# The FFN down projection in two pairs of column blocks with alternating chunks, eleven of 44 units per layer with seven tile products

## The edit

The four column blocks of the down projection become two pairs. In a pair the chunks alternate: chunk u of the first block, then chunk u of the second, which together are a unit of eight tile products. Of the 22 units of the first pair six (4, 7, ..., 19), and of the second five (5, 8, ..., 17), use seven tile products. Other than for gate and up, the activation tiles differ from unit to unit, so each such unit's combinations are made anew by VectorE (`mix_hidden`), copied by ScalarE (`high_mix`) and split by VectorE (`low_mix`). The weight sums lie in the upper half of the FFN's input `hT_hi` and `hT_lo`, which is no longer needed there. What the sums give is added to the residual stream in `collect`. The last four units of the second pair go block by block, so that its first block ends four chunks earlier. Gate and up keep their seven-product units.

```diff
...
+class Plan:
+    def __init__(self, units, sevens=(), tail=0):
+        self.units, self.sevens = units, sevens
+        self.seq = [(u, g) for u in range(units - tail) for g in range(2)]
+        self.seq += [(u, g) for g in range(2) for u in range(units - tail, units)]
+        self.first = tuple(2 * u for u in sevens)
+        self.second = tuple(2 * u + 1 for u in sevens)
+        self.after = tuple(2 * u + 2 for u in sevens)
+GATE_UP, GATE_UP_LAST = Plan(IN_CHUNKS, (3, 6)), Plan(IN_CHUNKS)
+GATE_UP_PARTS = tuple(u // 2 for u in GATE_UP.sevens)
 PAIR_CHUNKS = 2 * IN_CHUNKS
-SEVEN_UNITS = (3, 6)
...
+TAIL_UNITS = 4
+DOWN = (Plan(DOWN_CHUNKS, (4, 7, 10, 13, 16, 19)), Plan(DOWN_CHUNKS, (5, 8, 11, 14, 17), TAIL_UNITS))
+MIX_MAKE, MIX_HIGH, MIX_LOW = 6, 5, 4
+GATE_UP_HIGH, GATE_UP_LOW = (1, 6), (2, 7)
+DOWN_NEXT = 7
+DOWN_DONE = 2 * DOWN_CHUNKS - TAIL_UNITS
+DOWN_DONE_T = DOWN_DONE + 2
...
+        guest.enter_context(nc.sbuf_tensor("kept_h", [P, KT + KT // 2, SEQ], F32))
+        down_raw = guest.enter_context(nc.sbuf_tensor("down_raw", [P, 4, BLOCK], F32))
+        guest.close()
         hT_hi = sb("hT_hi", [P, KT, SEQ], F32R)
...
+        gate_up_sums = (sum_hi, sum_lo, sum_raw)
+        down_sums = tuple(h[:, KT // 2:KT, :].rearrange("p (s a) q -> p s (a q)", a=2) for h in (hT_hi, hT_lo)) + (down_raw,)
...
-                for b in range(QT):
-                    load_block(ffn_w_down[layer], b, range(DOWN_CHUNKS))
+                for half, plan in enumerate(DOWN):
+                    for u, g in plan.seq:
+                        load_block(ffn_w_down[layer], 2 * half + g, [u])
...
-            def run_pair(pair, previous, banks, layer=None, seven=True):
+            def run_pair(pair, plan, side_T, weights, banks, events, fresh=False, end=False):
                 adds, sums = pair_banks(pair, *banks)
                 wait(pe, y0_copied, tally.at("partial"))
                 wait(pe, partial_made, tally.at("partial"))
                 t_banks[0] = sums[2]
...
+                for c, (u, g) in enumerate(plan.seq):
+                    for event in events.get(c, ()):
+                        after(*event)
+                    if c in plan.first:
+                        i = plan.first.index(c)
+                        if i == 0:
+                            pe.wait_ge(T_free, tally.at("t"))
+                        if fresh:
+                            tally.add("mix")
+                            pe.wait_ge(mixes_split, tally.at("mix"))
+                        seven_first(side_T, u, adds, sums, i == 0, i == len(plan.sevens) - 1)
+                    elif c in plan.second:
+                        i = plan.second.index(c)
+                        seven_second(side_T, u, i % 2, weights, adds, sums, i == 0, i == len(plan.sevens) - 1)
+                        if i == len(plan.sevens) - 1:
+                            tally.add("partial")
                     else:
-                        product(stream_T, (adds[c % 2], adds[2 + c % 2]), c // 2, range(IN_CHUNKS), c < 2, c >= PAIR_CHUNKS - 2)
-                if seven:
-                    tally.add("partial")
+                        product(side_T, (adds[g], adds[2 + g]), u, range(plan.units), u == 0, u == plan.units - 1,
+                                token_first=(end and c == len(plan.seq) - 1))
...
-                run_pair(PAIRS - 2, ("hidden", 0), banks)
-                run_pair(PAIRS - 1, ("hidden", 0), banks, seven=False)
+                run_pair(PAIRS - 2, GATE_UP, stream_T, gate_up_sums, banks, hidden)
+                run_pair(PAIRS - 1, GATE_UP_LAST, stream_T, None, banks, hidden)
+                run_pair(PAIRS, DOWN[0], hidden_T, down_sums, banks, hidden, fresh=True)
+                if layer == 0:
+                    events = {HOOK: [("stream", 0)], DOWN_NEXT: [("stream", 1)],
+                              DOWN_DONE_T: [("collected", 0), ("stream", 2)]}
+                else:
+                    events = {DOWN_NEXT: [("final", 1)]}
+                run_pair(PAIRS + 1, DOWN[1], hidden_T, down_sums, banks, events, fresh=True, end=(layer == 1))
                 parity[0] ^= 1
-                previous = [("hidden", 0)]
-                for j in range(QT):
-                    run_block(previous, hidden_T, DOWN_CHUNKS, (DOWN_CHUNKS - 2,) if j == 0 else (),
-                              end=(layer == 1 and j == QT - 1))
-                    previous = [("stream" if layer == 0 else "final", j)]
+                previous = [("stream", QT - 1)]
...
+            def high_mix(place):
+                tally.add("mix")
+                act.wait_ge(mixes_made, tally.at("mix"))
+                nc.scalar.activation(mix_hi[:, place], mix_raw[:, place], ACT.Copy).then_inc(mixes_hi, 1)
...
+            def mix_hidden(i, u):
+                place, part = i % 2, slice(u * CHUNK_KT, (u + 1) * CHUNK_KT)
+                mixes = mix_raw[:, place, :, :]
+                wait(dve, sums_used, tally.at("seven", -1 if i else 0))
+                whole = partial[:, 2 * TOK - 1, :].rearrange("p (a q) -> p a q", a=CHUNK_KT)
+                link(nc.vector.tensor_tensor(whole, aT_hi[:, part, :].bitcast(F32), aT_lo[:, part, :].bitcast(F32), ALU.add))
+                (a11, a21), (a12, a22) = ((whole[:, a, 0:P], whole[:, a, P:2 * P]) for a in range(CHUNK_KT))
+                link(nc.vector.tensor_tensor(mixes[:, 0, :], a22, a21, ALU.add))
+                link(nc.vector.tensor_tensor(mixes[:, 1, :], mixes[:, 0, :], a12, ALU.subtract))
+                nc.vector.tensor_tensor(mixes[:, 3, :], a11, mixes[:, 1, :], ALU.subtract)
+                nc.vector.tensor_tensor(mixes[:, 2, :], a12, a22, ALU.subtract).then_inc(mixes_made, 1)
+            def low_mix(place):
+                tally.add("mix")
+                dve.wait_ge(mixes_hi, tally.at("mix"))
+                nc.vector.tensor_tensor(mix_lo[:, place], mix_raw[:, place], mix_hi[:, place].bitcast(F32),
+                                        ALU.subtract).then_inc(mixes_split, 1)
...
+                if half is not None:
+                    dve.wait_ge(partial_made, tally.at("partial"))
+                    for t in range(TOK):
+                        for g in range(2):
+                            x = x_res[:, t, columns(2 * half + g)]
+                            last = nc.vector.tensor_tensor(x, x, partial[:, 2 * t + g, :], ALU.add)
+                    link(last)
...
+            def run_pair(pair, plan, weights, banks, events, mixes=None, half=None, end=False):
                 sums = pair_banks(pair, *banks)[1]
...
+                for c in range(len(plan.seq)):
                     ahead = c + AHEAD
-                    if seven and ahead in SEVEN_FIRST:
-                        sum_weights()
-                    if seven and ahead in SEVEN_AFTER:
-                        low_sums()
-                    splits(1, 1 if seven and ahead in SEVEN_SECOND else CHUNK_KT)
-                    if c == 0:
-                        if hidden is None:
-                            stage1a(*previous)
-                        else:
-                            take_pair(pair_banks(pair - 1, *banks)[0], layer)
-                    if c in MIX_LOW and hidden is None:
-                        place = MIX_LOW.index(c)
-                        dve.wait_ge(mixes_hi, len(SEVEN_UNITS) * layer + place + 1)
-                        nc.vector.tensor_tensor(mix_lo[:, place], mix_raw[:, place], mix_hi[:, place].bitcast(F32),
-                                                ALU.subtract).then_inc(mixes_split, 1)
-                    if c == HOOK:
-                        t_banks[0] = sums[2]
-                        stage2(*previous, hidden)
-                        t_banks[0] = T_BANKS
-                    if seven and c == COLLECT:
-                        collect(sums)
+                    if ahead in plan.first:
+                        sum_weights(weights)
+                    if ahead in plan.after:
+                        low_sums(weights)
+                    if not end or ahead < len(plan.seq):
+                        splits(1, 1 if ahead in plan.second else CHUNK_KT)
+                    for event in events.get(c, ()):
+                        event()
+                    if half is not None and c + MIX_MAKE in plan.first:
+                        i = plan.first.index(c + MIX_MAKE)
+                        mix_hidden(i, plan.sevens[i])
+                    if mixes is not None and c in mixes:
+                        low_mix(mixes.index(c) % 2)
+                    if plan.sevens and c == plan.after[-1]:
+                        collect(sums, half)
...
+                mixes = [tuple(c - MIX_LOW for c in plan.first) for plan in DOWN]
+                events = hidden_events(PAIRS, slice(FT - HPB, FT))
+                events[0] = [take_last]
+                run_pair(PAIRS, DOWN[0], down_sums, banks, events, mixes[0], half=0)
+                first_adds = pair_banks(PAIRS, *banks)[0]
```

(164 more changed lines are left out.)

82 lines of the change are left out of this document (33 added, 49 removed).

## What the kernel has to compute

```python
def swiglu(h, w_gate, w_up, w_down):
    return (jax.nn.silu(h @ w_gate) * (h @ w_up)) @ w_down      # w_down: (5632, 2048)
...
        x = x + jnp.concatenate([tok, cross], axis=-1) @ w_out
        x = x + swiglu(rms_norm(x, norm_ffn_g[i]), ffn_w_gate[i], ffn_w_up[i], ffn_w_down[i])
```

## The kernel as it stood

| what | value |
|---|---|
| median of 3 runs | 2392.85 us (2392.84 to 2393.2) |
| profiled execution, its own time | 2392.74 us |
| its span | 2391.0 us |
| TensorE (PE) busy | 2383.5 us, 100% of the span, 10718 matmuls |
| VectorE (DVE) busy | 1520.7 us, 64% |
| ScalarE (ACT) busy | 1168.9 us, 49% |
| chain that ended last | PE 98%, DVE 1%, ACT 1% |
| granted TensorE clock | 1.00 |
| VectorE busy in 1900 to 2000 us (gate and up, layer 1) | 79.11 us of 100 |
| VectorE busy in 2120 to 2240 us (down, layer 1) | 55.24 us of 120 |
| ScalarE busy in 2120 to 2240 us | 47.64 us of 120 |

### One profiled run, no edit

The page is one execution under the profiler, slowest core; times in us unless marked ns, Lnnn a source line. Parts: engine busy times, 40 slices in busy tenths (PEclk is TensorE's granted clock), DMA queues, the critical chain, the costliest instruction groups (busy, mean ns, idle before and its releaser), DMA issues.

```text
span 2391.0 us, 29141 instructions
## 1 busy us (share of the span) xinstructions
PE 2383.5 (100%) x10718; PEld 1929.3 (81%) x10718; DVE 1520.7 (64%) x1825; ACT 1168.9 (49%) x1469; POOL 55.9 (2%) x60
## 2 busy tenths in 40 slices
PE   9999999999999999999999999999999999999999
PEld 7888888887888888888888888887888888888887
DVE  6655666656877777754444546656877777854443
ACT  6645555555555554444443454445555555443333
POOL 1000110000000000000000000000000000000000
PEclk9999999999999999999999999999999999999999
DMA  7665555545655655655556755555655556555664
GB/s 251 199 192 155 159 164 162 163 163 176 200 187 194 192 178 191 194 185 186 180 188 187 236 159 174 166 178 169 202 185 197 189 185 200 189 181 185 197 196 144
DMA packets 230679, 440.99 MB, mean 184 GB/s; under 512 B 14637, under 2 KB 18866, under 8 KB 230322
## 3 DMA queue, kind: packets, MB, share of 16 engines
q1 hardware_dynamic: 224274, 430.01, 57.2%
q10 hardware_dynamic: 6304, 9.61, 1.2%
HBM read 437.45 MB, written 2.12 MB: 184 GB/s over the span
## 4 chain that ended last, share of the span: by engine, by line
PE 98%; DVE 1%; ACT 1%; DMA 0%; issue 0%; POOL 0%; ACTq 0%; DVEq 0%; POOLq 0%
PE bank L530 28%; PE bank L529 28%; PE bank L528 28%; PE bank L620 3%; PE bank L621 3%; PE bank L622 3%; PE bank L550 2%; PE bank L734 1%; PE bank L759 0%; DVE w_lo L1303 0%; PE bank L596 0%; PE bank L708 0%; PE bank L683 0%; PE bank L746 0%; DMA raw<-in_mem_w_kv_dram 0%; DVE aT_lo L1409 0%
## 5 line engine op out<-in xcount | busy, mean ns | idle before, releaser
L1303 DVE TENSOR_TENSOR w_lo<-raw,w_hi 128x1024 fp32r<-128x1024 f32 (+1 forms) x816 | 968.1, 1197 | 735.2 <-ACT w_hi L904 732.1
L904 ACT ACTIVATE w_hi<-raw 128x1024 fp32r<-128x1024 f32 (+1 forms) x816 | 843.7, 1038 | 1088.0 <-PE bank L530 1064.8
L528 PE MATMUL bank<-w_hi,hT_hi 128*128 128x512 f32 x1792 | 713.5, 398 | 0.0
L530 PE MATMUL bank<-w_hi,hT_lo 128*128 128x512 f32 x1792 | 711.9, 397 | 0.0
L529 PE MATMUL bank<-w_lo,hT_hi 128*128 128x512 f32 x1792 | 707.7, 395 | 0.0
L530 PE MATMUL bank<-w_hi,aT_lo 128*128 128x512 f32 x1152 | 458.7, 398 | 0.0
L528 PE MATMUL bank<-w_hi,aT_hi 128*128 128x512 f32 x1152 | 456.3, 396 | 0.8 <-DVE w_lo L1303 0.8
L529 PE MATMUL bank<-w_lo,aT_hi 128*128 128x512 f32 x1152 | 454.1, 394 | 0.0
L529 PEld LDWEIGHTS bank<-w_lo,hT_hi 128*128 128x128 f32 x1792 | 336.7, 188 | 80.7
L528 PEld LDWEIGHTS bank<-w_hi,hT_hi 128*128 128x128 f32 x1792 | 336.6, 188 | 79.1
L530 PEld LDWEIGHTS bank<-w_hi,hT_lo 128*128 128x128 f32 x1792 | 336.5, 188 | 79.0
(11 more groups left out here) (150 smaller groups left out, 1345.1 us busy)
## 6 DMA issues: line engine op xcount, KB each, us to landing
raw<-in_ffn_w_gate_dram SPq DMA_DIRECT2D x176, 512.0 KB, 3.8
raw<-in_ffn_w_up_dram SPq DMA_DIRECT2D x176, 512.0 KB, 4.5
raw<-in_ffn_w_down_dram SPq DMA_DIRECT2D x176, 512.0 KB, 4.1
raw<-in_a_w_in_dram SPq DMA_DIRECT2D x104, 512.0 KB, 3.8
raw<-in_b_w_in_dram SPq DMA_DIRECT2D x72, 512.0 KB, 3.7
raw<-in_a_w_out_dram SPq DMA_DIRECT2D x40, 512.0 KB, 3.9
raw<-in_b_w_out_dram SPq DMA_DIRECT2D x40, 512.0 KB, 3.8
raw<-in_mem_w_kv_dram SPq DMA_DIRECT2D x32, 512.0 KB, 4.8
```

Of the source, the lines that this page charges most:

```text
L528: nc.tensor.matmul(o, hi[:, k, rows], w_hi[:, slot, a, :], start=(first and a == 0), stop=False)
L530: last = nc.tensor.matmul(o, lo[:, k, rows], w_hi[:, slot, a, :], start=False, stop=(last_one and a == CHUNK_KT - 1))
L904: nc.scalar.activation(w_hi[:, slot, 0:tiles], raw[:, slot, 0:tiles], ACT.Copy).then_inc(hi_ready, 1)
L1303: nc.vector.tensor_tensor(w_lo[:, slot, 0:tiles], raw[:, slot, 0:tiles], w_hi[:, slot, 0:tiles].bitcast(F32), ALU.subtract).then_inc(chunk ...
```

## Timing with the edit

New time over old: 0.9935, so faster.

The kernel after takes 2377.36 us (median of 4 runs, 2377.26 to 2377.5), against 2392.87 us (2392.84 to 2393.2) before: 15.51 us less, a ratio of 0.9935 with a 95% interval of 0.9918 to 0.9952.

A forecast was written before the change was run, and what follows sets the result against it. TensorE was taken to bound the kernel: 2392.85 us less 15.4 us for 66 removed matmuls plus 0.5 us for new waits gave 2377.9 us, range 2376.6 to 2381.5, with VectorE's added work expected to fit.

The forecast's parts named there:

- allowance for new waits: 0.5 us added for new TensorE waits, mostly where layer 0's transposes meet the first seven-product units of the second pair.
- price of a matmul: Down projection: ScalarE's copies come each 2.80 us per 12-matmul chunk, so 0.233 us a matmul, 15.4 us for 66.
- VectorE's round: Down projection, three units: VectorE's work 14.2 us, at most 15.8, of TensorE's 16.1; fits with 0.5 to 1 us for links, turns.
- The prediction's rival: VectorE's round with links is 16.8 us or more; 22 units wait 0.7 us each, giving 2393 us; within 0.2% had 0.04.

## Review

### Why the prediction was right

The prediction took TensorE as the bound throughout and VectorE's added work as one that fits, and came to 2377.9 us. The measured time is 2377.36 us. Its mechanism held; one small term, an allowance for new waits, did not.

**The cause.** The kernel is faster by 15.5 us because TensorE makes 66 matmuls fewer while it sets the pace throughout. Leaving out the same 66 matmuls in the kernel before, with nothing put in their place, gave 15.3 us (2377.63 us). Keeping the pairs of column blocks and the alternating chunks with all eight tile products gave nothing (2393.14 us against 2392.91). The two together leave 0.2 us, no more than the runs of one kernel differ among themselves, for another cause to explain.

**The price of a matmul, right.** The prediction priced a matmul at 0.233 us, read from the step between two of ScalarE's copies that each wait for TensorE: 2.80 us for a chunk of 12. The record of each matmul in the trace is 0.39 to 0.40 us long, and by that price the gain would have been 26 us. The layers gained 7.80 and 7.78 us for 33 matmuls each, 0.236 us for one. The Trainium skill, in "Perfetto Trace Analysis", section "Identifying the Most-Contended Engine", says that the busy share of matmuls is no good measure of how close a kernel is to its roofline, because they are pipelined. This trace agrees that they overlap, with a record of 0.39 us where one starts each 0.233 us; the page has pipelined matmuls look smaller in a trace, and here the records, whose ends are modelled, are longer than the step. The Trainium skill's "VectorE: DVE Perf Modes", in the section "The TRN2 errata — SBUF-src ops pay a fixed extra latency per instruction", states `max(60, 6+FD)` cycles at 2.4 GHz for a matmul, an estimated 0.216 us for 512 columns and 14.2 us for 66 of them. Here the granted clock was 1.00, the level of 2.4 GHz, and the measured step of 0.233 us decides.

**VectorE's round, right in its verdict and near in size.** With a seven-product unit in every three units, the work repeats in rounds of three units, 69 matmuls or 16.10 us of TensorE. The prediction summed VectorE's work in a round to 14.2 us, and let half a microsecond to one come on top for its turns with ScalarE. The durations sum to 14.2 us as forecast, with the 128-column operations at 0.29 us, as it had estimated them from longer ones. On the trace VectorE is busy for 13.56 us of the 16.10, since an operation starts before the one ahead has quite ended (the 0.69 us one at 2181.48 is followed at 2182.09). The Trainium skill's "VectorE: DVE Perf Modes", in the same section, states (N + 151) / 0.96 ns for a float32 tensor_tensor add of N columns. This trace agrees at 128 columns, for one add and three subtractions (an estimated 291 ns by the formula, 286 to 294 measured).

**The allowance for new waits, too large.** The step that was off is the 0.5 us allowed for new waits, mostly in layer 0's down projection, where the transposes meet the first seven-product units. TensorE waited for none of the new sums and combinations: in both down projections together four steps from matmul to matmul are 0.32 us and the rest at most 0.25, and the kernel before has five of 0.32 us. The weight splits run three chunks ahead and the combinations are made six chunks ahead of their use, which may be what takes up the burst; no run here changes either distance.

**The way in which it could have failed is real, but farther off.** The prediction's rival was a VectorE round of 16.8 us or more that paces TensorE. With 1.5 us more VectorE work in each seven-product unit the kernel took 2377.32 us, with no change, and VectorE was busy for 14.94 of the 16.09 us, with 0.76 us of waits for ScalarE left. With 3.6 us more the same waits of 0.76 us stood, the round came to 18.03 us and the kernel, in one run, to 2412.6 us. From 3.63 us added and 1.93 us of growth the room is an estimated 1.7 us in each round, so VectorE's own round, its turns with ScalarE included, is about 14.4 us. Once the round is too long, every round pays the whole excess (18 rounds x 1.93 = 34.8 of 35.2 us). The rival let each of 22 units pay; 18 rounds did, as the rounds lie between the seven-product units of a pair.

### What to carry to other kernels

Where one engine sets the pace and the others wait for it, work that is taken off it is worth its step, read from start to start at the same place (here 0.233 us for a matmul whose record is 0.39 us long), and work that is given to another engine is free as long as that engine's work in a round, with its turns, stays under the round of the first. Sum the round of the engine that takes the work over the repeating period, not over the stage (here 13.56 of 16.10 us in the round, 84%, against 94.56 of 120 us, 79%, over a wider stretch): the tightest period decides. Idle time in a round in which the engine waits for its turn can be room or not; adding work to that engine until the round grows measures it (here an estimated 1.7 of 2.5 us were room).

### What the runs showed that was not expected

With 1.5 us more VectorE work in each seven-product unit, VectorE was busy for 14.94 us of a 16.09 us round, 93%, with ScalarE and TensorE taking turns with it, and TensorE listed no new wait.

With 3.6 us more, where VectorE set the pace, TensorE's listed waits in the down projections come to 13.2 + 5.2 + 2.2 = 20.6 us in 51 waits, while the kernel lost 35.2 us. One of these waits in TensorE's timeline (start us, us):

```profile
2192.57 0.39 PE L653 MATMUL bank<-w_hi,mix_lo 128*128 128x512 f32 x1
2193.67 0.50 PE L651 MATMUL bank<-hT_hi,mix_hi 128*128 128x512 f32 x1 [0.72 <-DVE hT_lo L1365]
2194.01 0.40 PE L652 MATMUL bank<-hT_lo,mix_hi 128*128 128x512 f32 x1
2194.25 0.40 PE L653 MATMUL bank<-hT_hi,mix_lo 128*128 128x512 f32 x1
```

The wait is listed as 0.72 us, from the modelled end of the matmul ahead, but the step from start to start is 1.10 us where 0.233 would do: 0.87 us lost. The matmul right behind is late too, 0.34 us after the one that waited. Over the 51 waits the steps from start to start lose 28.9 us, and the steps right behind them, 0.31 to 0.34 us each, another 4.8: 33.7 of the 35.2 us, of which the list shows 20.6. The length of the round, start to start, gave the loss right; the list of waits did not.
